# A hybrid decoder layer on eight cores: the convolution's last tap and the bf16 copy on POOL, in a planned order

## The chip, the cores and the metric

The kernel runs as one program on the 8 cores of one Trainium2 chip. Each core works on its own data; there is no exchange between the cores. The metric is the device time of one execution, in microseconds, on the slowest of the 8 cores. The profile is of one execution, on its slowest core (core 1).

## What is computed

One layer of a decoder on x of 4 x 4096 x 1024 float32: RMSNorm, one projection into q, k, v (attention) and u, g (recurrence), differential attention with 4 heads, an RG-LRU recurrence beside it, an output projection, and an MLP with squared ReLU. What the change touches is the recurrence's path:

```python
def causal_depthwise_conv(u, w, b):
    S = u.shape[1]
    up = jnp.pad(u, ((0, 0), (CONV_WIDTH - 1, 0), (0, 0)))
    out = b
    for k in range(CONV_WIDTH):
        out = out + up[:, k:k + S] * w[k]
    return out
...
    u = causal_depthwise_conv(lru_u, conv_w[l], conv_b[l])
    lru_out = rg_lru(u, w_rg[l], b_rg[l], w_ig[l], b_ig[l], lru_L[l]) * jax.nn.gelu(lru_g)
```

CONV_WIDTH is 4. rg_lru makes two gates by small block-diagonal matmuls from the convolved u (r and i), a decay a = exp(..r..), and the recurrence h = a*h + sqrt(1-a^2)*i*u over time, done by a scan instruction.

## The kernel before

Two cores share one batch element. Each core computes k, v, u and the recurrence for all 4096 positions of its element, but q, attention output, gate g, output projection and MLP only for its own half, 2048 positions (every second block of 128). Everything is held transposed: channels on the partitions, time along the free dimension.

**Stages.** (1) x comes in 8 chunks of 512 positions; ACT squares it (item `sq`), PE sums by a matmul with ones (`ones`), ACT makes 1/rms (`rt`), DVE scales (`h`). (2) Attention: 16 parts n (4 heads times 4 query blocks), each with two maps; 640 steps G in all. A step is one score matmul `S` (128 keys by 512 queries), half of an `exp` on ACT (one for two steps), and one `PV`. The projections k, q, v of a part run between the steps. (3) Beside it the recurrence: 8 rows r of 512 positions times 4 channel groups cg, 32 units i = 4r + cg. (4) The output projection `o` (into x1T) begins near the end of attention, then the MLP in 8 slices, the last norm and the stores.

**One unit of the recurrence**, by engine: PE `u` (8 matmuls, L798); DVE `ubcopy` (PSUM to ub, L1262); ACT `uc0` (tap 3: uc = ub*w3 + b, L1022); DVE `conv` (three more taps, each uc += ub[shifted]*w, L1274, then the bf16 copy ucb, L1279); PE `gr` and `gi` (one matmul each from ucb, L807); ACT `tanhr`, `tanhi`, `exps`; DVE `iiu` (L1284). When a row's four units are there, ACT makes the square root (`window`), DVE runs `scan` (a multiply L1298 and the scan L1303, four times), PE `g`, ACT and DVE the gate (`gsq`, `garg`, `gtanh`, `gate`).

**Order.** Each engine executes its list strictly in order, with semaphore waits ahead of an instruction. For PE, ACT and DVE the lists come from `plan()`: a list scheduler on the host that has a duration for each kind of item (`COST`), needs, and an aim in steps of attention (`at`). It always takes the engine that can start first, and there the item of the lowest `rank`. Constants steer it: `EARLY` (how many steps before its aim an item of PE goes ahead of the steps of attention), `AHEAD` (how far ahead of its aim an item may be placed at all), `LRU_FIRST` and `LRU_STEPS` (the first aim of the recurrence and the distance of its rows), `lead` (the aims of the 8 chunks of x). `plan()` gives each projection, gate or norm item one of two PSUM banks as well (`BANK_OF`); PE waits in `pe_bank` until the bank's last user has been read.

**POOL** casts weights to bf16 from three staging tiles `wst` (`pool_weights`): wgate and wu, wg, then for each head h = 1 to 3 its wqkv (8 pieces of 128 x 384, L640), and wout (16 pieces, L643). Between them it makes `rstd`, a power on 4 columns (L653), for each attention part; DVE's `attb` waits for it. Its order is written out by hand in `pool_program`:

```python
            pool_rstd(e, 0)
            pool_rstd(e, 1)
            pool_weights(e, *pieces_of("wgate"))
            pool_weights(e, *pieces_of("wu"))
            pool_rstd(e, 2)
            pool_weights(e, *pieces_of("wg"))
            for h in range(1, NH):
                pool_weights(e, *pieces_of("wqk", h))
                pool_rstd(e, 4 * h - 1)
```

There is one tile wqk_b for all heads, so a head's cast waits until the last q, k and v of the head before are projected, and the first k of the new head waits for the cast. All DMAs are issued by SP, the weights' each after the cast that frees its `wst` tile.

Of the kernel before, what the change touches and what calls it, by code (L numbers as in the profile page):

```python
# [17 lines left out]
NH = 4  # L18
# [74 lines left out]
def pieces_of(kind, a=None):  # L93
# [6 lines left out]
COST = {"k": ("PE", 0.87), "q": ("PE", 0.87), "v": ("PE", 0.94), "u": ("PE", 0.87), "g": ("PE", 0.9),  # L100
        "gr": ("PE", 0.22), "gi": ("PE", 0.22), "attT": ("PE", 0.3), "ones": ("PE", 0.87), "o": ("PE", 0.87),
        "onesE": ("PE", 0.87),
        "sq": ("ACT", 1.05), "consts": ("ACT", 1.5), "rt": ("ACT", 1.4), "uc0": ("ACT", 0.8), "tanhr": ("ACT", 0.68),
        "tanhi": ("ACT", 0.68), "exps": ("ACT", 1.5), "window": ("ACT", 4.65), "gsq": ("ACT", 0.6),
        "gtanh": ("ACT", 0.64), "sqE": ("ACT", 1.05), "rtE": ("ACT", 1.4),
        "po": ("DVE", 0.85), "ssq": ("DVE", 1.35), "attb": ("DVE", 1.1), "attTev": ("DVE", 0.43), "h": ("DVE", 1.24),
        "kev": ("DVE", 1.35), "qev": ("DVE", 1.35), "vev": ("DVE", 0.7), "ubcopy": ("DVE", 0.85),
        "conv": ("DVE", 3.05), "iiu": ("DVE", 0.7), "scan": ("DVE", 2.2), "garg": ("DVE", 0.69),
        "gate": ("DVE", 1.55), "oadd": ("DVE", 0.7), "hm": ("DVE", 1.3)}
LAG = 0.25  # L110
X_US = 1.9

EARLY = {"ones": 4, "gi": 16, "onesE": -2, "g": 2, "attT": 8, "k": -2, "o": -8, "v": -2, "gr": 16, "u": 2, "q": -2}
AHEAD = 109
LRU_STEPS = 51
LRU_FIRST = 84


def plan():
# [20 lines left out]

    end = [NSTART[n + 1] - 1 for n in range(16)]

    lead = [-60, -95, -34, -14, -32, -30, 2, 52]
    for c in range(8):
        before = XSLOT[c][1]
        for q in range(4):
# [14 lines left out]
    for n in range(16):  # L161
        h, I = n // 4, n % 4

        if I == 0:
            lo, hi = (NSTART[n - 1] + 36, NSTART[n] - 6) if n else (-36, -20)
        else:
            lo, hi = NSTART[n - 1] + 8 * I - 2, NSTART[n] + 8 * I - 4
        old = end[4 * ((n - 5) // 4) + 3] if n >= 5 else None
        if n % 4 == 0 and n:
            add(("cast", h), [("q", n - 1, 1), ("k", n - 1, 1, 1), ("v", n - 1, 1, 1), ("rstd", n - 2), ("wg",)], lo,  # L170
                7.0, "POOL")
        units = [("k", n, 0), ("v", n, 0), ("q", n), ("k", n, 1), ("v", n, 1)]
        if I:
            units = [("q", n), ("k", n, 0), ("v", n, 0), ("k", n, 1), ("v", n, 1)]
        for i, w in enumerate(units):
            g = w[2] if len(w) > 2 else 1
            at = lo + (hi - lo) * i / 4
            gone = None if n < 2 else ("S", end[n - 2]) if w[0] == "q" else ("PV", old) if old else None
            done = w + (1,)
            add(w + (0,), [("cast0", 0) if n == 0 else None, ("cast", h) if n or w[0] != "k" else None,  # L180
                           ("h", 2 * I + g, 1 if w[0] == "k" else 3), gone], at)
            add(done, [w + (0,), ("h", 2 * I + g, 3), ("cast", h)], at)
            if w[0] == "k":
                add(("kev", n, g), [done, ("S", old) if n >= 5 else None], at)
            elif w[0] == "v":
                add(("vev", n, g), [done, ("PV", old) if n >= 5 else None], at)
            else:
                add(("qev", n), [done, ("S", end[n - 2]) if n >= 2 else None], at)

    for G, (n, m, kb) in enumerate(STEPS):  # L190
# [15 lines left out]
            add(("po", n, m, int(kb == 8 * I + 7)), [("PV", G), ("attb", n - 1) if n and m == 0 else None], G, 0.85 + 0.2 * m)  # L206
        if m == 1 and kb == 8 * I + 7:
            add(("ssq", n), [("po", n, 1, 1), ("attT", n - 1) if n else None], G)
            add(("rstd", n), [("ssq", n), ("cast", (n + 1) // 4) if n % 4 == 3 and n < 15 else None], G, 1.15, "POOL")
            add(("attb", n), [("rstd", n)], G)  # L210
            if n < 15:
                add(("attT", n), [("attb", n)], G + 6)
                add(("attTev", n), [("attT", n)], G + 6)

    add(("wu",), [("x", 7, 3), ("rstd", 1)], NSTART[2], 10.0, "POOL")
    add(("wg",), [("wu",), ("rstd", 2)], NSTART[3], 9.0, "POOL")
    for r in range(8):
        for cg in range(4):
            i = 4 * r + cg
            at = LRU_FIRST + LRU_STEPS * (r + (0.0, 0, 0.25, 0.3)[cg])  # L220
            two("u", (i,), [("wu",), ("h", 7, 3), ("uc0", i - 2) if i >= 2 else None], at)
            add(("ubcopy", i), [("u", i, 1), ("conv", i - 2) if i >= 2 else None], at)
            add(("uc0", i), [("ubcopy", i), ("scan", i - 4) if r else None, ("h", 7, 3)], at)
            add(("conv", i), [("uc0", i), ("gi", i - 2) if i >= 2 else None], at)
            p = cg // 2
            add(("gr", i), [("conv", i)] + ([("scan", i - 4), ("gate", r - 1, p)] if r else []), at)
            add(("gi", i), [("gr", i), ("iiu", i - 2) if i >= 2 else None, ("gate", r - 1, i % 2) if r else None], at)
            add(("tanhr", i), [("gr", i)] + ([("scan", i - 4), ("gate", r - 1, p)] if r else []), at)
            add(("tanhi", i), [("gi", i), ("iiu", i - 2) if i >= 2 else None, ("gate", r - 1, i % 2) if r else None],
                at)  # L230
            add(("exps", i), [("tanhr", i), ("gate", r - 1, p) if r else None], at)
            add(("iiu", i), [("tanhi", i), ("conv", i)], at)
# [8 lines left out]
            add(("gtanh", r, p), [("garg", r, p)], at)  # L241
            add(("gate", r, p), [("gtanh", r, p), ("scan", 4 * r + 2 * p + 1)], at)

    add(("wo",), [("g", 7, 1, 1), ("u", 31, 1), ("rstd", 13)], 500, 18.0, "POOL")
    for I in range(3):
        add(("x1", I), [("q", 15, 1), ("v", 15, 1, 1), ("g", 7, 1, 1), ("wo",) if I == 0 else None], 560, 9.0, "DMA")
        for fc in range(8):
# [46 lines left out]
    def rank(item, t):  # L294

        name = item[0]
        if eng[item] == "PE":
            due = aim[item] - len(seen["S"])
            if name in ("S", "PV"):
                return (1, 0 if name == "S" else 1)  # L300
            return (0, due) if due <= EARLY.get(name, 0) else (2, due)
        if eng[item] == "ACT":
            if name == "exp":
                return (1, 0)
            early = 2 * len(seen["exp"]) - len(seen["PV"]) >= 1 and len(seen["S"]) - 2 * len(seen["exp"]) < 4
            return (0 if early else 2, aim[item])
        if eng[item] == "DVE":
            first = {"po": 0, "ubcopy": 2, "kev": 0, "vev": 0, "qev": 0, "attTev": 0, "conv": 4,
                     "iiu": 4, "scan": 4, "ssq": 1, "h": 1, "gate": 2, "garg": 0}
            return (first.get(name, 3), aim[item])  # L310
        return (0, aim[item])

# [37 lines left out]
def build_program():  # L350
# [31 lines left out]
    with ExitStack() as es:  # L382
# [272 lines left out]
        def pool_wqk0(e):  # L655
# [5 lines left out]
                                    op0=ALU.mult, op1=ALU.mult)  # L661
            i.then_inc(S["wqk0p"], 1)

        def pool_program(e):
            e.memset(ones_bf[:], 1.0)
            e.memset(epsc[:], EPS)
# [2 lines left out]
            e.memset(mhalf[:], -0.5)  # L669
            e.memset(Vr[:, :, :, 128:129], 1.0).then_inc(S["poolc"], 1)  # L670
            pool_wqk0(e)
            pool_rstd(e, 0)
            pool_rstd(e, 1)
            pool_weights(e, *pieces_of("wgate"))
            pool_weights(e, *pieces_of("wu"))
            pool_rstd(e, 2)
            pool_weights(e, *pieces_of("wg"))
            for h in range(1, NH):
                pool_weights(e, *pieces_of("wqk", h))
                pool_rstd(e, 4 * h - 1)  # L680
                pool_rstd(e, 4 * h)
                pool_rstd(e, 4 * h + 1)
                if h < 3:
                    pool_rstd(e, 4 * h + 2)
            pool_weights(e, *pieces_of("wo"))
            pool_rstd(e, 14)
            pool_weights(e, *pieces_of("wup", 0))
            pool_rstd(e, 15)
            pool_weights(e, pieces_of("wup", 1)[0], len(PIECES) - 1)
# [318 lines left out]
            e.wait_ge(S["ln"], c + 1)  # L1008
            e.activation(out=rt[c % 2][:], in_=rt[c % 2][:], func=AF.Exp, scale=-0.5).then_inc(S["rt"], 1)

        def act_uc0(e, i):

            r, cg = i // 4, i % 4
            if i == 0:
                e.wait_ge(S["h"], 32)
                e.wait_ge(S["dvec"], 4)
                e.wait_ge(S["poolc"], 2)
                e.preload_act_table_set(SET_EXP)
            e.wait_ge(S["ubcopy"], i + 1)
            if r > 0:  # L1020
                e.wait_ge(S["scan"], i - 3)
            e.activation(out=uc[cg], in_=ub[i % 2][:, 4:516], func=AF.Identity, bias=pcol(PC_CB + cg),  # L1022
                         scale=pcol(PC_CW + cg * 4 + 3)).then_inc(S["uc0"], 1)

        def act_tanhr(e, i):
            r, cg = i // 4, i % 4
            e.wait_ge(S["gr"], i + 1)
            if r > 0:
                e.wait_ge(S["scan"], i - 3)
# [59 lines left out]
        def act_work(e):  # L1089
            for name, *ix in ORDER["ACT"]:  # L1090
# [5 lines left out]
                    act_consts(e)  # L1096
                elif name == "rt":
                    act_rt(e, *ix)
                elif name == "uc0":
                    act_uc0(e, *ix)  # L1100
                elif name == "tanhr":
                    act_tanhr(e, *ix)
                elif name == "tanhi":
# [145 lines left out]
        def dve_ubcopy(e, i):  # L1249

            r, cg = i // 4, i % 4
            b = ub[i % 2]
            if r == 0:
                e.memset(b[:, 0:4], 0.0).then_inc(S["uhead"], 1)
            else:
# [8 lines left out]
        def dve_conv(e, i):  # L1264
# [314 lines left out]
```

## Time and profile before

| what | value |
|---|---|
| median of 3 runs (lowest, highest) | 1147.89 us (1147.24, 1148.96) |
| the profiled execution: its time | 1147.91 us |
| span of its slowest core (core 1) | 1146.9 us |
| spans of the 8 cores | 1141.3 to 1146.9 us |
| mean granted TensorE clock, by core | 0.979 to 0.989 |

The span is from the first to the last instruction of a core. Beside it lie 1.0 us of the execution's own time. Busy time of PE is modelled from matmuls in flight, so a PE that is busy is not always at its peak; PEld is the weight load beside it. "POOL" is GpSimd, "SP" the queue that issues DMAs.

### The profile page before, as it was taken

What the parts mean: (1) busy time and instruction counts of PE and PEld (TensorE: products, weight loads), DVE (VectorE), ACT (ScalarE), POOL (GpSimd) and SP (SyncE); (2) the same over time, 40 slices, a digit from 0 to 9 for tenths busy, and PEclk for the clock granted to TensorE, in tenths of its full rate; (3) what the DMA queues carried; (4) which work ended last, traced back from release to release, by engine and by line L of the source; (5) the groups of instructions that cost most, each with busy time, mean ns of one, the idle gap of its engine ahead of it and who ended that gap; (6) DMA issues with size and microseconds to landing.
All of it is one profiled execution on the core that took longest, in us unless ns stands there. A gap on an engine that the chain in (4) does not pass through costs nothing.

```text
span 1146.9 us, 22975 instructions; the slowest of 8 cores (1141.3 to 1146.9 us)
## 1 busy us (share of the span) xinstructions
PE 1059.8 (92%) x7464; PEld 590.2 (51%) x7464; DVE 690.7 (60%) x1375; ACT 592.0 (52%) x766; POOL 156.5 (14%) x216
## 2 busy tenths in 40 slices
PE   4889979999998999989999989999999999999993
PEld 1456556656665656656664534444444444444441
DVE  2777668987888888788534445433344344333465
ACT  3678878778887788877763433201310231023232
POOL 2001050000200000200302015301310221030000
PEclk7989999999999999999999999999999999999998
DMA  8861130000100000100548006502420332040036
GB/s 242 265 176 51 44 103 3 2 23 1 37 2 3 23 2 2 37 3 2 149 124 269 4 28 187 142 12 76 146 74 1 109 111 74 1 120 1 1 98 196
DMA packets 45858, 84.49 MB, mean 74 GB/s; under 512 B 4016, under 2 KB 8496, under 8 KB 45744
## 3 DMA queue, kind: packets, MB, share of 16 engines
q1 hardware_dynamic: 45744, 83.01, 24.8%
q8 instruction: 66, 1.08, 0.4%
q14 instruction: 48, 0.39, 0.1%
HBM read 74.61 MB, written 8.39 MB: 72 GB/s over the span
## 4 chain that ended last, share of the span: by engine, by line
PE 68%; DVE 16%; issue 6%; DMA 4%; ACT 2%; POOL 1%; DVEq 1%; SPq 1%; ACTq 0%; POOLq 0%
PE PS L908 18%; PE P L966 18%; PE PS L715 6%; PE P L735 6%; PE P L853 4%; PE P L785 4%; PE P L798 3%; PE P L759 3%; DVE area_l L1274 3%; DVE area_l L1303 2%; PE P L772 2%; DVE hT L1398 2%; DMA attn_mixT<-wqkv 1%; PE P L818 1%; DVE area_l L1298 1%
## 5 line engine op out<-in xcount | busy, mean ns | idle before, releaser
L1126 ACT ACTIVATE QT<-PS 128x512 f32<-128x512 f32 x128 | 76.1, 597 | 303.2 <-PE PS L908 297.0
L983 ACT ACTIVATE pt<-PS 128x1024 bf16<-128x1024 f32 (+2 forms) x197 | 171.4, 893 | 55.2 <-PE P L735 20.7
L715 PE MATMUL PS<-QT,KT 68*128 68x512 bf16 (+3 forms) x640 | 166.9, 348 | 12.1 <-ACT pt L983 8.2
L1448 DVE TENSOR_TENSOR hT<-P,hT 128x512 f32<-128x512 f32 x128 | 87.9, 691 | 120.3 <-PE P L966 120.3
L966 PE MATMUL P<-attn_mixT,Vr 128*128 128x512 bf16 x512 | 131.4, 379 | 2.1 <-DVE hT L1448 2.1
L966 PE MATMUL P<-lru_mixT,area_w 128*128 128x512 bf16 x512 | 131.4, 379 | 0.0
L983 ACT ACTIVATE attn_mixT<-PS 128x1024 bf16<-128x1024 f32 (+3 forms) x123 | 108.6, 898 | 17.8 <-PE PS L715 9.5
L908 PE MATMUL PS<-area_l,area_w 128*128 128x512 bf16 x512 | 111.2, 379 | 0.0
L735 PE MATMUL P<-Vr,pt 128*128 128x129 bf16 x1336 | 104.4, 220 | 1.8 <-DVE att L1183 1.0
L735 PEld LDWEIGHTS P<-Vr,pt 128*128 128x128 bf16 x1336 | 87.0, 97 | 25.5 <-issue 3.3
L1391 DVE SCALAR_TENSOR_TENSOR lru_mixT<-PS,QT 128x512 bf16<-128x512 f32 x64 | 44.2, 691 | 66.3 <-ACT QT L1126 66.3
L653 POOL TENSOR_TENSOR sm<-sm,mhalf 128x4 f32<-128x4 f32 x16 | 18.8, 1176 | 472.5 <-DVE sm L1200 472.5
L966 PEld LDWEIGHTS P<-attn_mixT,Vr 128*128 128x128 bf16 x512 | 50.0, 98 | 63.0 <-issue 3.1
L1391 DVE SCALAR_TENSOR_TENSOR attn_mixT<-PS,QT 128x512 bf16<-128x512 f32 x64 | 43.8, 690 | 64.0 <-ACT QT L1126 64.0
L966 PEld LDWEIGHTS P<-lru_mixT,area_w 128*128 128x128 bf16 x512 | 50.1, 98 | 60.4
L908 PEld LDWEIGHTS PS<-area_l,area_w 128*128 128x128 bf16 x512 | 50.1, 98 | 60.4
L715 PEld LDWEIGHTS PS<-QT,KT 68*128 68x128 bf16 x640 | 53.4, 98 | 53.3 <-issue 22.4
L1274 DVE SCALAR_TENSOR_TENSOR area_l<-area_l,pv 128x512 f32<-128x512 f32 x96 | 72.9, 759 | 6.8
L759 PE MATMUL P<-hT,wqk_b 128*128 128x512 bf16 x256 | 67.0, 396 | 10.2 <-DVE hT L1219 5.4
L785 PE MATMUL P<-wqk_b,hT 128*128 128x128 bf16 x1024 | 67.0, 224 | 6.6 <-DVE KT L1229 3.6
L785 PEld LDWEIGHTS P<-wqk_b,hT 128*128 128x128 bf16 x1024 | 61.9, 101 | 13.2 <-issue 11.1
L735 PE MATMUL P<-Vr,attn_mixT 128*128 128x129 bf16 x840 | 67.4, 220 | 0.4 <-DVE att L1186 0.4
(120 smaller groups left out, 1549.6 us busy)
## 6 DMA issues: line engine op xcount, KB each, us to landing
wst<-wup SPq DMA_DIRECT2D x64, 256.0 KB, 3.4
wst<-wdn SPq DMA_DIRECT2D x64, 256.0 KB, 3.2
area_l<-xf SPq DMA_DIRECT2D x20, 512.0 KB, 11.9
hT<-xo SPq DMA_DIRECT2D x4, 2048.0 KB, 14.2
yT<-hT SPq DMA_DIRECT2D x16, 512.0 KB, 5.2
wst<-wqkv SPq DMA_DIRECT2D x24, 192.0 KB, 2.6
lru_mixT<-xf SPq DMA_DIRECT2D x8, 512.0 KB, 11.4
wst<-wout SPq DMA_DIRECT2D x16, 256.0 KB, 3.5
```

Of the source, the lines that this page charges most:

```text
L715: i = e.matmul(out[:, col0:512], lhsT=kT, rhs=QT[0:68, n % 2, m, col0:512], start=True, stop=not diag)
L735: i = e.matmul(PO[qi // 2][:, qi % 2, :], lhsT=pt[PLACE[G // 2][0]][:, G % 2, qi * 128:(qi + 1) * 128], rhs=Vr[:, piece % NRING, kb % 8, : ...
L759: i = e.matmul(fill(("k", n, g))[:], lhsT=wqk_b[:, c, 128:256], rhs=hT[:, c, t0:t0 + 512], start=(c == 0), stop=(c == 7))
L785: i = e.matmul(fill(("v", n, g))[:, b * 128:(b + 1) * 128], lhsT=hT[:, c, t0:t0 + 128], rhs=wqk_b[:, c, 256:384], start=(c == 0), stop=(c ...
L853: i = e.matmul(fill(("o", I, fc))[:], lhsT=wo_b[:, kc, fc * 128:(fc + 1) * 128], rhs=mix, start=(kc == 0), stop=(kc == 7))
L908: i = e.matmul(P[ui % 4][:], lhsT=wup_of(s, c)[:, j * 128:(j + 1) * 128], rhs=hmT[:, c, tt * 512:(tt + 1) * 512], start=(c == 0), stop=(c ...
L966: i = e.matmul(P[4 + di % 4][:], lhsT=wdn_g[j // 4][:, j % 4, fc * 128:(fc + 1) * 128], rhs=actT[j // 4][:, j % 4, tt * 512:(tt + 1) * 512 ...
L983: e.activation(out=pt[place][:, :, col0:512], in_=PS[p % 2][:, :, col0:512], func=AF.Exp).then_inc(S["exp"], 1)
L1126: e.activation(out=sqm[ui % 2], in_=P[ui % 4][:], func=AF.Square).then_inc(S["upsq"], 1)
L1274: e.scalar_tensor_tensor(out=uc[cg], in0=b[:, 1 + k:513 + k], scalar=pcol(PC_CW + cg * 4 + k), in1=uc[cg], op0=ALU.mult, op1=ALU.add).then ...
L1391: e.scalar_tensor_tensor(out=actT[s][:, j, tt * 512:(tt + 1) * 512], in0=P[ui % 4][:], scalar=0.0, in1=sqm[ui % 2], op0=ALU.is_gt, op1=ALU ...
L1448: e.tensor_tensor(out=x1T[:, fc, tsl], in0=P[4 + di % 4][:], in1=x1T[:, fc, tsl], op=ALU.add).then_inc(S["x2add"], 1)
```

## The change

- `uc0`, the tap of the convolution that starts uc, goes from ACT (an activation) to POOL (a tensor_scalar from ub to uc).
- The bf16 copy of uc to ucb, the end of `conv` on DVE, becomes an item `ucb` of its own, a tensor_copy on POOL. `gr` then waits for it.
- POOL's order now comes from `plan()` (`pool_work`), up to rstd 14. The casts of wqkv and wout go there in four parts, so that other items can stand between the parts. The needs that tied rstd to casts and wu, wg to rstd 1 and 2 are gone.
- DVE waits in `ubcopy` for the last tap of the unit two before, and in `iiu` for that of its own unit (both were implied before).
- The planner's constants change: `EARLY`, `AHEAD` 109 to 145, `LRU_STEPS` 51 to 52, `lead`, the rank of ACT (other items go ahead of an exp only when two steps of exp results are in store, not one), and the rank of `oadd` on DVE. So the lists of PE, ACT and DVE and the PSUM banks may change everywhere up to the last planned item.

```diff
@@ -100,19 +100,19 @@
-        "sq": ("ACT", 1.05), "consts": ("ACT", 1.5), "rt": ("ACT", 1.4), "uc0": ("ACT", 0.8), "tanhr": ("ACT", 0.68),
+        "sq": ("ACT", 1.05), "consts": ("ACT", 1.5), "rt": ("ACT", 1.4), "uc0": ("POOL", 0.85), "ucb": ("POOL", 0.7), "tanhr": ("ACT", 0.68),
-        "conv": ("DVE", 3.05), "iiu": ("DVE", 0.7), "scan": ("DVE", 2.2), "garg": ("DVE", 0.69),
+        "conv": ("DVE", 2.5), "iiu": ("DVE", 0.7), "scan": ("DVE", 2.2), "garg": ("DVE", 0.69),
-EARLY = {"ones": 4, "gi": 16, "onesE": -2, "g": 2, "attT": 8, "k": -2, "o": -8, "v": -2, "gr": 16, "u": 2, "q": -2}
-AHEAD = 109
-LRU_STEPS = 51
+EARLY = {"ones": 16, "gi": 2, "onesE": 4, "g": 2, "attT": 16, "k": -2, "o": -8, "v": -2, "gr": -2, "u": 2, "q": -2}
+AHEAD = 145
+LRU_STEPS = 52
 LRU_FIRST = 84
...
-    lead = [-60, -95, -34, -14, -32, -30, 2, 52]
+    lead = [-64, -139, -38, -20, -42, -34, 12, 64]
...
         if n % 4 == 0 and n:
-            add(("cast", h), [("q", n - 1, 1), ("k", n - 1, 1, 1), ("v", n - 1, 1, 1), ("rstd", n - 2), ("wg",)], lo,
-                7.0, "POOL")
+            for part in range(4):
+                add(("cast", h, part) if part < 3 else ("cast", h),
+                    [("q", n - 1, 1), ("k", n - 1, 1, 1), ("v", n - 1, 1, 1), ("wg",),
+                     ("cast", h, part - 1) if part else None], lo, 1.75, "POOL")
...
-            add(("rstd", n), [("ssq", n), ("cast", (n + 1) // 4) if n % 4 == 3 and n < 15 else None], G, 1.15, "POOL")
+            add(("rstd", n), [("ssq", n)], G, 1.15, "POOL")
-    add(("wu",), [("x", 7, 3), ("rstd", 1)], NSTART[2], 10.0, "POOL")
-    add(("wg",), [("wu",), ("rstd", 2)], NSTART[3], 9.0, "POOL")
+    add(("wu",), [("x", 7, 3)], NSTART[2], 10.0, "POOL")
+    add(("wg",), [("wu",)], NSTART[3], 9.0, "POOL")
     for r in range(8):
...
             two("u", (i,), [("wu",), ("h", 7, 3), ("uc0", i - 2) if i >= 2 else None], at)
             add(("ubcopy", i), [("u", i, 1), ("conv", i - 2) if i >= 2 else None], at)
-            add(("uc0", i), [("ubcopy", i), ("scan", i - 4) if r else None, ("h", 7, 3)], at)
-            add(("conv", i), [("uc0", i), ("gi", i - 2) if i >= 2 else None], at)
+            add(("uc0", i), [("ubcopy", i), ("scan", i - 4) if r else None, ("h", 7, 3), ("wu",)], at)
+            add(("conv", i), [("uc0", i)], at)
+            add(("ucb", i), [("conv", i), ("gi", i - 2) if i >= 2 else None], at)
             p = cg // 2
-            add(("gr", i), [("conv", i)] + ([("scan", i - 4), ("gate", r - 1, p)] if r else []), at)
+            add(("gr", i), [("ucb", i)] + ([("scan", i - 4), ("gate", r - 1, p)] if r else []), at)
...
-    add(("wo",), [("g", 7, 1, 1), ("u", 31, 1), ("rstd", 13)], 500, 18.0, "POOL")
+    for part in range(4):
+        add(("wo", part) if part < 3 else ("wo",), [("g", 7, 1, 1), ("u", 31, 1), ("cast", 3),
+            ("wo", part - 1) if part else None], 500, 4.5, "POOL")
...
-            early = 2 * len(seen["exp"]) - len(seen["PV"]) >= 1 and len(seen["S"]) - 2 * len(seen["exp"]) < 4
+            early = 2 * len(seen["exp"]) - len(seen["PV"]) >= 2 and len(seen["S"]) - 2 * len(seen["exp"]) < 4
-            first = {"po": 0, "ubcopy": 2, "kev": 0, "vev": 0, "qev": 0, "attTev": 0, "conv": 4,
-                     "iiu": 4, "scan": 4, "ssq": 1, "h": 1, "gate": 2, "garg": 0}
+            first = {"po": 0, "ubcopy": 2, "kev": 0, "vev": 0, "qev": 0, "attTev": 0, "oadd": 1,
+                     "conv": 4, "iiu": 4, "scan": 4, "ssq": 1, "h": 1, "gate": 2, "garg": 0}
...
+        def pool_uc0(e, i):
+
+            r, cg = i // 4, i % 4
+            if i == 0:
+                e.wait_ge(S["h"], 32)
+            e.wait_ge(S["ubcopy"], i + 1)
+            if r > 0:
+                e.wait_ge(S["scan"], i - 3)
+            e.tensor_scalar(out=uc[cg], in0=ub[i % 2][:, 4:516], scalar1=pcol(PC_CW + cg * 4 + 3),
+                            scalar2=pcol(PC_CB + cg), op0=ALU.mult, op1=ALU.add).then_inc(S["uc0"], 1)
+
+        def pool_ucb(e, i):
+            e.wait_ge(S["conv"], 3 * i + 3)
+            if i >= 2:
+                e.wait_ge(S["gi"], i - 1)
+            e.tensor_copy(out=ucb[i % 2], in_=uc[i % 4]).then_inc(S["ucb"], 1)
+        def pool_part(e, kind, a, part):
+
+            lo, hi = pieces_of(kind, a)
+            step = (hi + 1 - lo) // 4
+            pool_weights(e, lo + part * step, lo + part * step + step - 1)
+
+        def pool_work(e):
+            for name, *ix in ORDER["POOL"]:
+                if name == "uc0":
+                    pool_uc0(e, *ix)
+                elif name == "ucb":
...
+                elif name == "wg":
+                    pool_weights(e, *pieces_of("wg"))
+                elif name == "wo":
+                    pool_part(e, "wo", None, ix[0] if ix else 3)
+                elif name == "cast" and ix[0] > 0:
+                    pool_part(e, "wqk", ix[0], ix[1] if len(ix) > 1 else 3)
...
             pool_wqk0(e)
-            pool_rstd(e, 0)
-            pool_rstd(e, 1)
-            pool_weights(e, *pieces_of("wgate"))
-            pool_weights(e, *pieces_of("wu"))
-            pool_rstd(e, 2)
-            pool_weights(e, *pieces_of("wg"))
-            for h in range(1, NH):
-                pool_weights(e, *pieces_of("wqk", h))
-                pool_rstd(e, 4 * h - 1)
-                pool_rstd(e, 4 * h)
-                pool_rstd(e, 4 * h + 1)
-                if h < 3:
-                    pool_rstd(e, 4 * h + 2)
-            pool_weights(e, *pieces_of("wo"))
-            pool_rstd(e, 14)
+            pool_work(e)
...
-        def act_uc0(e, i):
-
+        def act_tanhr(e, i):
             r, cg = i // 4, i % 4
             if i == 0:
-                e.wait_ge(S["h"], 32)
                 e.wait_ge(S["dvec"], 4)
                 e.wait_ge(S["poolc"], 2)
                 e.preload_act_table_set(SET_EXP)
-            e.wait_ge(S["ubcopy"], i + 1)
-            if r > 0:
-                e.wait_ge(S["scan"], i - 3)
-            e.activation(out=uc[cg], in_=ub[i % 2][:, 4:516], func=AF.Identity, bias=pcol(PC_CB + cg),
-                         scale=pcol(PC_CW + cg * 4 + 3)).then_inc(S["uc0"], 1)
-
-        def act_tanhr(e, i):
...
+            if i >= 2:
+                e.wait_ge(S["conv"], 3 * i - 3)
...
-            e.wait_ge(S["conv"], 3 * i + 3)
-            if i >= 2:
-                e.wait_ge(S["gi"], i - 1)
-            e.tensor_copy(out=ucb[i % 2], in_=uc[cg]).then_inc(S["ucb"], 1)
         def dve_iiu(e, i):
             r, cg = i // 4, i % 4
+            e.wait_ge(S["conv"], 3 * i + 3)
             e.wait_ge(S["tanhi"], i + 1)
```

## Rows read from the trace of the kernel before

**Rows 1.** The page: span, and busy time of each engine.

```profile
span 1146.9 us, 22975 instructions; the slowest of 8 cores (1141.3 to 1146.9 us)
...
PE 1059.8 (92%) x7464; PEld 590.2 (51%) x7464; DVE 690.7 (60%) x1375; ACT 592.0 (52%) x766; POOL 156.5 (14%) x216
```

**Rows 2.** Busy time in stretches: stretch, length, busy by engine, PEclk, DMA, GB/s.

```profile
60.00:110.00 50.00, 44.34 (x403) 28.99 (x402) 39.96 (x83) 37.60 (x46) 5.44 (x6) 0.93 0.42 113
110.00:560.00 450.00, 414.19 (x3896) 275.72 (x3894) 364.33 (x850) 360.38 (x456) 47.91 (x57) 0.99 0.09 25
560.00:655.00 95.00, 93.49 (x756) 55.64 (x754) 39.25 (x78) 53.20 (x61) 14.77 (x19) 1.00 0.47 145
...
700.00:1000.00 300.00, 300.00 (x1392) 135.99 (x1390) 120.92 (x176) 50.69 (x86) 58.84 (x91) 1.00 0.28 82
```

**Rows 3.** PE's waits, 110 to 560 us: total, times, longest (25 rows in all).

```profile
PE P L798 <- DVE area_l L1262: 3.8, 3, 1.4
PE PS L715 <- ACT attn_mixT L983: 3.7, 7, 1.7
PE P L785 <- DVE KT L1229: 3.6, 2, 2.6
PE PS L715 <- ACT pt L983: 3.6, 10, 0.7
PE P L759 <- POOL wqk_b L640: 2.7, 1, 2.7
...
PE P L807 <- DVE area_l L1279: 1.7, 2, 1.3
...
PE P L798 <- POOL area_w L637: 1.5, 1, 1.5
...
PE P L807 <- issue: 0.2, 1, 0.2
```

**Rows 4.** PE's waits, 60 to 110 us.

```profile
PE PS L715 <- ACT pt L983: 4.1, 1, 4.1
```

**Rows 5.** Groups by line, 55 to 560 us: busy, mean ns | idle before.

```profile
L1274 DVE SCALAR_TENSOR_TENSOR area_l<-area_l,pv 128x512 f32<-128x512 f32 x96 | 72.9, 759 | 6.8
...
L1022 ACT ACTIVATE area_l<-area_l,pv 128x512 f32<-128x512 f32 x32 | 25.8, 812 | 6.7 <-DVE area_l L1262 3.5 <-DVE area_l L1303 3.0
...
L640 POOL TENSOR_SCALAR wqk_b<-wst,pv 128x384 bf16<-128x384 f32 x24 | 19.4, 818 | 33.1 <-PE P L785 24.0 <-DMA wst<-wqkv 8.8
...
L1279 DVE CAST area_l<-area_l 128x512 bf16<-128x512 f32 x32 | 14.2, 442 | 5.4 <-DVE area_l L1274 5.2
...
L643 POOL CAST area_w<-wst 128x512 bf16<-128x512 f32 x6 | 3.6, 612 | 2.9 <-DMA wst<-wout 2.9
```

**Rows 6.** Three lines alone: ns shortest/median/longest, first and last start.

```profile
L637 POOL TENSOR_SCALAR area_w<-wst,pv x16: 691/692/1117, 107.0 to 156.0; 128x512 bf16<-128x512 f32 x16
...
L1274 DVE SCALAR_TENSOR_TENSOR area_l<-area_l,pv x96: 739/750/1080, 123.7 to 519.4; 128x512 f32<-128x512 f32 x96
...
L660 POOL TENSOR_SCALAR wqk_b<-attn_mixT,pv x4: 578/1592/2597, 21.3 to 27.0; 128x384 bf16<-128x384 f32 x4
```

**Rows 7.** Timeline of POOL and DVE, 146 to 151 us: start, length.

```profile
146.44 3.03 POOL L637 TENSOR_SCALAR area_w<-wst,pv 128x512 bf16<-128x512 f32 x3
...
145.96 2.95 DVE L1274 SCALAR_TENSOR_TENSOR area_l<-area_l,pv 128x512 f32<-128x512 f32 x3
149.09 0.67 DVE L1279 CAST area_l<-area_l 128x512 bf16<-128x512 f32 x1 [0.17 <-DVE area_l L1274]
```

**Rows 8.** Timeline of POOL and PE: last casts of wqkv 3 and wout, first users.

```profile
471.13 0.95 POOL L640 TENSOR_SCALAR wqk_b<-wst,pv 128x384 bf16<-128x384 f32 x1 [1.52 <-DMA wst<-wqkv]
...
472.28 1.03 PE L759 MATMUL P<-hT,wqk_b 128*128 128x512 bf16 x4
...
572.10 1.24 POOL L643 CAST area_w<-wst 128x512 bf16<-128x512 f32 x2 [1.71 <-DMA wst<-wout]
...
596.54 1.02 PE L853 MATMUL P<-attn_mixT,area_w 128*128 128x512 bf16 x4 [0.18 <-issue]
```

More of the change, by code:

```diff
@@ L662, in pool_wqk0 @@
             i.then_inc(S["wqk0p"], 1)
+        def pool_uc0(e, i):
[21 more added lines that the diff above has]
+                elif name == "ucb":
+                    pool_ucb(e, *ix)
+                elif name == "rstd" and ix[0] < 15:
+                    pool_rstd(e, *ix)
+                elif name == "wu":
+                    pool_weights(e, *pieces_of("wgate"))
+                    pool_weights(e, *pieces_of("wu"))
+                elif name == "wg":
[4 more added lines that the diff above has]
+                    pool_part(e, "wqk", ix[0], ix[1] if len(ix) > 1 else 3)
         def pool_program(e):
@@ L1018, in act_uc0 @@
                 e.preload_act_table_set(SET_EXP)
-            e.wait_ge(S["ubcopy"], i + 1)
-            if r > 0:
-                e.wait_ge(S["scan"], i - 3)
-            e.activation(out=uc[cg], in_=ub[i % 2][:, 4:516], func=AF.Identity, bias=pcol(PC_CB + cg),
-                         scale=pcol(PC_CW + cg * 4 + 3)).then_inc(S["uc0"], 1)
-        def act_tanhr(e, i):
-            r, cg = i // 4, i % 4
             e.wait_ge(S["gr"], i + 1)
@@ L1098, in act_work @@
                     act_rt(e, *ix)
-                elif name == "uc0":
-                    act_uc0(e, *ix)
                 elif name == "tanhr":
```

## The prediction

> **What bounds the kernel now.** I read the page first: PE is busy for 1059.8 of 1146.9 us, no other engine for more than 60% [rows 1]. PE's idle time, 87 us, is all that a change to the other engines can win. The stretches say where it lies [rows 2]. From 700 to 1000 us PE is never idle, and from 560 to 655 us for 1.5 us. From 60 to 110 us it is idle for 5.7 us, and from 110 to 560 us, where the recurrence runs beside attention, for 450 - 414.2 = 35.8 us. DVE is busy there for 81% and ACT for 80%: nothing is full, but PE's list is in a fixed order, and it stops where another engine's item comes later than the planner thought. So the third view was PE's waits from 110 to 560 us, 25 rows with 34.2 us [rows 3]. By who came last: DVE 19.4 us in many small waits (a PSUM bank not yet emptied, or ucb not yet there), ACT 8.6 us (scores waiting for an exp), POOL 4.6 us, the rest unexplained issue. From 60 to 110 us one wait for an exp has 4.1 us [rows 4].
>
> The sum is made against the profiled execution, 1147.91 us, of which 1146.9 us are the span; the median of the runs, 1147.89 us, is the same for this purpose. A difference under 0.2% (2.3 us) can't be told from none.
>
> **ACT loses uc0.** 32 activations by 812 ns are 25.8 us [rows 5]. ACT is busy 360.4 us of the 450 us; it becomes about 335. Its idle time grows from 90 to 115 us, and an exp is late less often. It can give back at most its 8.6 us of PE's waits, at least nothing; I take a third, **-3 us**. The new rank of ACT (other items ahead of an exp only with two steps in store) aims at the wait of 4.1 us before 110 us [rows 4]: between -4 and +2, since the other items come later for it; I take **-2 us**.
>
> **DVE loses the bf16 copy, and gets POOL's company.** Removed: 32 copies by 442 ns, 14.2 us, and 5.2 of the 5.4 us that DVE stood waiting for its own last tap before them [rows 5]; together 19.4 us. Added: POOL and DVE hold each other up. At 145.96 us three taps of the convolution take 2.95 us while POOL runs three casts of 128 x 512, and the copy after them takes 0.67 us [rows 7]; the mean of a unit's three taps with the idle time before them is (72.9 + 6.8) / 32 = 2.49 us, and of a copy 0.44 [rows 5]. That is 0.46 + 0.23 = 0.69 us for three POOL instructions, 0.23 us each. The change adds 64 POOL instructions that read SBUF, 32 taps and 32 copies. Lower bound: nothing (POOL's work falls where DVE reads PSUM). Upper bound: each costs the 330 ns by which the slowest tap stands over the median [rows 6], 21 us. I take the pair that is of the same kinds and size, 64 x 0.23 = 14.7 us. So DVE nets 19.4 - 14.7 = 5 us, a bit over 1% of its 364 us. Of its 19.4 us of PE's waits I take **-3 us**; between -8 and +7.
>
> The Trainium skill ("SBUF — State Buffer", section "Who interferes with whom") says that a DVE instruction with two SBUF inputs and a GpSimd instruction that reads SBUF take the same read interface by an exclusive lock, and the second blocks until the first is through. All three taps, `iiu`, the multiply and the scan are of that kind. The trace agrees in kind, though a tap stretched by 0.33 us at most lost less than one whole POOL instruction (691 ns alone) [rows 6]. By the rule at its full length DVE's loss would be three times my term; that is rival D.
>
> **POOL gets 64 instructions.** Alone, a tap like the cast with a multiply takes 691 ns [rows 6], the copy like the cast of wout 612 [rows 5]: 32 x 1.30 = 42 us. The nearest row for how contention stretches them is L640, 818 ns in the mean; its kind takes 578 ns alone [rows 5, 6], 1.4 times. So 59 us; with its 48 us of now [rows 2] POOL is busy for a quarter of the stretch, no bound. It is latency that counts: uc0 takes about 0.95 us instead of 0.81, and ucb comes from another engine, with two hand-overs, each taken like DVE's own (5.4 us / 32 = 0.17), and 0.85 us instead of 0.17 + 0.44. PE waited for ucb for only 1.7 us [rows 3], since `gr` stands some steps behind, and now it is planned even later (its EARLY goes from 16 to -2). Behind a POOL that waits for conv stand rstd and the weight casts, and DVE's attb and PE's attT behind rstd. I take **+2 us**; between 0 and 32 x (0.34 + 0.85 - 0.61) = 19, if every unit's lateness reached PE.
>
> **Casts in quarters, and needs dropped.** wu and wg no longer wait for an rstd: PE's waits of 1.5 us for the last piece of wu and of 2.7 us for the cast of head 1, which began late behind wg, should go: **-4 us**, between -4.2 and 0. Against it: the cast for head 3 ends at 472.08 us, and PE's first use is at 472.28 [rows 8]. There is 0.2 us of slack, so POOL items let in between the quarters come straight onto PE, unless the planner has moved that k. The same 8 pieces, 8 DMAs of SP and 3 staging tiles are in play, so a pause between quarters stops SP's next loads too. Two items by 0.95 us, in one or two of three heads: **+2 us**, between 0 and 6.
>
> **The end of the recurrence.** Its rows are 52 steps apart instead of 51, 8 steps later at the end. The taps' starts run over 396 us for seven rows and a bit [rows 6], about 1.06 us a step: 8 us later. The casts of wout end at 573.3 us and their first user starts at 596.5 [rows 8]; the loads of x1 follow them on SP and stand between, so the cover is under 23 us. Cost nothing; if the cover is gone, each us by which the first user is late counts in full. The new aims of the x chunks (`lead`) move norm work about before 110 us: chunk 7 up to 12 steps later, while the recurrence's first tap runs at 123.7 us [rows 6]; I count nothing, and 2 us either way.
>
> Sum: -3 - 2 - 3 + 2 - 4 + 2 = -8 us, so **1140 us**.
>
> **Rivals.** (A) *POOL's pace ends on DVE and PE: slower.* DVE runs in order, so conv i waits for POOL's uc0 with everything behind it (bank evacuations, po). Beside long two-input DVE instructions POOL's taps took 1592 ns in the median [rows 6], against 812 on ACT: 32 x 0.76 = 24 us of lateness, half of it hidden, 12 us; with the 21 us of stretched DVE instructions and 19.4 removed DVE is 14 us worse. PE takes all of it, keeping 9 us of the other gains: +5, 1153 us. It decides from a mean POOL tap over some 1.1 us. For it: the planner reckons 0.85 us and knows nothing of contention. Against: the list has slack, and DVE is idle for a fifth of the time.
> (B) *No change.* PE's waits come from the planner's errors anywhere; a new list has other, equally many waits, and what is won at one place is lost at the next: 1148 us. For it: the 25 small rows, none over 3.8 us.
> (C) *More is won.* With ACT and POOL early everywhere, their 13.2 us go, the 4.1 us too, and 19.4 of DVE's shrink by a half while the new costs stay at 4: 8.6 + 4.6 + 4.1 + 9.7 - 4 = 23 at most; I give 15, 1133 us.
> (D) *Full blocking.* Each of the 64 POOL instructions stops DVE for its whole length: 32 x 0.69 + 32 x 0.61 = 42 us, 23 us more than DVE sheds. DVE's idle time of 86 us hides about half: 1147.9 + 12 = 1160 us. Against it: the slowest of 96 taps lost only 0.33 us [rows 6]. The port rule of the Trainium skill named above is the reason to list it.
> That the change doesn't do what it says is unlikely: the instructions themselves move by the diff.
>
> **Numbers.** The forecast (1136 to 1145.6 us) has 0.40, C 0.16, B 0.19, A and the lost cover together 0.21, D 0.04. Faster 0.56, same 0.19, slower 0.25. The range is 1131 to 1153 us: it takes in C's centre and A's. Faster cases hold most of it, so the likeliest one's own range is 1136 to 1146.
>
> **What the profile after would show.** Right: PE's idle time from 110 to 560 us falls to about 29 us; ACT's busy time there to 335; taps of DVE at 0.80 us or so in the mean; POOL's uc0 under 1.1 us; no wait for wu, and short ones for wqkv. Wrong: DVE long idle ahead of its taps with POOL as releaser; taps over 0.86 us; PE waiting for ucb by over 5 us; the first `o` matmul pushed behind 600 us. If all steps are seen and the time stays, B is right.

## The result, and the profile after

The changed kernel takes 1155.03 us (median of 6 runs, 1153.82 to 1156.07) against 1148.29 us before (6 runs): a ratio of 1.0059, 95% interval 1.0046 to 1.0072, or 6.7 us slower. The forecast was 1140 us, faster. The sum had the wrong sign, and the time lies above the range. Some executions of every kernel run slower, with a lower granted clock on half of the cores, and the ratios here and below leave them out while the medians don't: for e11 the two disagree, and the ratio counts.

The page of the changed kernel, its span and busy times:

```profile
span 1153.2 us, 23037 instructions; the slowest of 8 cores (1143.4 to 1153.2 us)
...
PE 1064.4 (92%) x7464; PEld 594.2 (52%) x7464; DVE 681.6 (59%) x1343; ACT 569.6 (49%) x734; POOL 205.3 (18%) x280
```

Against [rows 1], DVE and ACT do less, by 9.1 and 22.4 us, and POOL 48.8 us more. PE is busy for 4.6 us more with the same matmuls, and idle for 88.8 instead of 87.1 us. These are the slowest cores of two executions; as a mean of the six cores whose profile has all 7464 matmuls, PE is busy for 1063.2 us against 1062.1, so most of the 4.6 us is the difference between cores. The same stretches as in [rows 2]:

```profile
60.00:110.00 50.00, 39.18 (x342) 25.87 (x341) 34.01 (x65) 32.09 (x40) 13.15 (x13) 0.90 0.53 158
110.00:560.00 450.00, 414.85 (x3876) 276.67 (x3874) 353.61 (x815) 336.79 (x423) 85.40 (x107) 0.98 0.06 17
560.00:655.00 95.00, 92.72 (x776) 56.93 (x777) 42.54 (x93) 57.25 (x66) 17.64 (x26) 1.00 0.49 156
```

From 60 to 110 us PE lost 5.2 us more than before. The long stretch is idle for 35.2 us, as before; but it should have been 29. PE's waits, first from 60 to 110 us, then from 110 to 560 us (29 rows there):

```profile
PE PS L747 <- ACT pt L1015: 5.4, 1, 5.4
PE P L860 <- DVE attb L1226: 5.1, 1, 5.1
```

```profile
PE P L860 <- DVE attb L1226: 6.2, 2, 5.8
PE P L839 <- ACT area_l L1052: 2.1, 3, 1.2
PE PS L747 <- ACT attn_mixT L1015: 1.9, 3, 1.1
PE P L830 <- DVE area_l L1284: 1.8, 1, 1.8
...
PE P L791 <- POOL wqk_b L645: 0.7, 1, 0.7
...
PE P L839 <- POOL area_l L684: 0.5, 1, 0.5
```

Two waits stand out, 5.1 and 5.8 us, both of the transpose `attT` (L860) for DVE's `attb`. Before, the same waits were short, again first from 60 to 110 us, then from 110 to 560 us:

```profile
PE P L828 <- DVE attb L1206: 1.2, 1, 1.2
```

```profile
PE P L828 <- DVE attb L1206: 1.4, 2, 1.0
```

DVE isn't their cause: attb waits for rstd, on POOL. POOL's timeline (start, length, idle before):

```profile
84.86 2.03 POOL L638 CAST wgate_b<-wst 128x512 bf16<-128x512 f32 x2 [57.47 <-DMA wst<-wgate]
...
98.57 0.69 POOL L642 TENSOR_SCALAR area_w<-wst,pv 128x512 bf16<-128x512 f32 x1 [0.67 <-DMA wst<-wu]
99.23 1.02 POOL L658 TENSOR_TENSOR sm<-sm,mhalf 128x4 f32<-128x4 f32 x1
107.34 0.69 POOL L642 TENSOR_SCALAR area_w<-wst,pv 128x512 bf16<-128x512 f32 x1 [7.09 <-DMA wst<-wg]
...
118.14 0.69 POOL L642 TENSOR_SCALAR area_w<-wst,pv 128x512 bf16<-128x512 f32 x1 [1.59 <-DMA wst<-wg]
118.79 1.02 POOL L658 TENSOR_TENSOR sm<-sm,mhalf 128x4 f32<-128x4 f32 x1
```

And on DVE the end of each rstd's input (L1220), then attb with what it stood waiting for:

```profile
84.54 0.17 DVE L1220 TENSOR_SCALAR sm<-sm 128x4 f32<-128x4 f32 x1
...
100.37 1.14 DVE L1226 SCALAR_TENSOR_TENSOR attb<-att,sm,pv 128x128 bf16<-128x128 f32 x4 [5.62 <-POOL sm L658]
...
111.64 0.47 DVE L1220 TENSOR_SCALAR sm<-sm 128x4 f32<-128x4 f32 x1
...
119.92 1.14 DVE L1226 SCALAR_TENSOR_TENSOR attb<-att,sm,pv 128x128 bf16<-128x128 f32 x4 [5.29 <-POOL sm L658]
```

POOL's list is now: wu, rstd 0, wg, rstd 1. Before, rstd 0 and 1 ran as soon as DVE had their input, and the casts came behind them:

```profile
84.18 1.90 POOL L653 TENSOR_TENSOR sm<-sm,mhalf 128x4 f32<-128x4 f32 x1 [56.61 <-DVE sm L1200]
104.85 1.01 POOL L653 TENSOR_TENSOR sm<-sm,mhalf 128x4 f32<-128x4 f32 x1 [18.78 <-DVE sm L1200]
105.81 1.23 POOL L633 CAST wgate_b<-wst 128x512 bf16<-128x512 f32 x2
```

The planner dated the cast of wu from the load of x chunk 7 and gave it 10 us. On the chip POOL stood until 84.86 us for the load of wgate, then worked through the pieces until 99.2 us, many of them behind their loads, and rstd 0, whose input was there at 84.7 us, sat behind. The second time it was wg until 118.8 us, with the input there at 112.1 us. DVE waits in order, so its list stood too, and PE's. The stall has a second price, in PE's clock (stretches of 5 us of the changed kernel, PEclk is the third figure from the end):

```profile
115.00:120.00 5.00, 0.36 (x3) 0.08 (x1) 0.08 (x1) 1.55 (x2) 3.21 (x5) 0.86 0.49 139
120.00:125.00 5.00, 3.79 (x28) 3.16 (x29) 1.49 (x5) 0.98 (x2) 0.00 (x0) 0.50 0.12 37
```

After the idle time PE ran at half its clock (1.2 instead of 2.4 GHz) from 120 to 125 us; in the kernel before, PEclk was 1.00 in both stretches. After the first stall it was 0.66 from 100 to 105 us.

### The profile page after: what moved, and what is told of

It is laid out like the page before. It is cut to its first block, busy times and chain, and to the rows that moved or that the text cites. A ratio compares the mean times of both kernels' runs of the same rounds, so it can differ in the third digit from the quotient of the medians.

```text
span 1153.2 us, 23037 instructions; the slowest of 8 cores (1143.4 to 1153.2 us)
## 1 busy us (share of the span) xinstructions
PE 1064.4 (92%) x7464; PEld 594.2 (52%) x7464; DVE 681.6 (59%) x1343; ACT 569.6 (49%) x734; POOL 205.3 (18%) x280
## 4 chain that ended last, share of the span: by engine, by line
PE 68%; DVE 15%; issue 6%; DMA 4%; ACT 3%; POOL 2%; SPq 1%; DVEq 1%; ACTq 0%; POOLq 0%
PE P L998 18%; PE PS L940 18%; PE PS L747 6%; PE P L767 6%; PE P L885 5%; PE P L817 4%; PE P L830 3%; PE P L791 3%; DVE area_l L1322 2%; DVE hT L1417 2%; PE P L804 1%; DVE area_l L1296 1%; PE P L850 1%; DMA attn_mixT<-wqkv 1%; DVE area_l L1317 1%
## 5 line engine op out<-in xcount | busy, mean ns | idle before, releaser
L1015 ACT ACTIVATE pt<-PS 128x1024 bf16<-128x1024 f32 (+2 forms) x197 | 170.6, 892 | 74.8 <-PE PS L751 26.6
L747 PE MATMUL PS<-QT,KT 68*128 68x512 bf16 (+3 forms) x640 | 166.8, 349 | 10.5 <-ACT pt L1015 8.1
L767 PE MATMUL P<-Vr,pt 128*128 128x129 bf16 x1336 | 108.2, 223 | 2.5 <-DVE att L1206 2.3
L791 PE MATMUL P<-hT,wqk_b 128*128 128x512 bf16 x256 | 64.9, 390 | 10.5 <-DVE hT L1239 5.6
L940 PE MATMUL PS<-area_l,KT 128*128 128x512 bf16 x256 | 65.7, 379 | 1.7 <-DVE attn_mixT L1410 1.7
```

The lines of the kernel that those rows point to most:

```text
L747: i = e.matmul(out[:, col0:512], lhsT=kT, rhs=QT[0:68, n % 2, m, col0:512], start=True, stop=not diag)
L767: i = e.matmul(PO[qi // 2][:, qi % 2, :], lhsT=pt[PLACE[G // 2][0]][:, G % 2, qi * 128:(qi + 1) * 128], rhs=Vr[:, piece % NRING, kb % 8, : ...
L791: i = e.matmul(fill(("k", n, g))[:], lhsT=wqk_b[:, c, 128:256], rhs=hT[:, c, t0:t0 + 512], start=(c == 0), stop=(c == 7))
L940: i = e.matmul(P[ui % 4][:], lhsT=wup_of(s, c)[:, j * 128:(j + 1) * 128], rhs=hmT[:, c, tt * 512:(tt + 1) * 512], start=(c == 0), stop=(c ...
L1015: e.activation(out=pt[place][:, :, col0:512], in_=PS[p % 2][:, :, col0:512], func=AF.Exp).then_inc(S["exp"], 1)
```

## The experiments

All ratios are to the kernel before on the same chip, with 95% intervals.

**e1, e2, e9: the order of POOL's first items.** e1 edits the list alone:

```diff
+_pool = [x for x in ORDER["POOL"] if x not in (("rstd", 0), ("rstd", 1))]
+_pool.insert(_pool.index(("wu",)), ("rstd", 0))
+_pool.insert(_pool.index(("wg",)), ("rstd", 1))
```

> The changed kernel with one edit: in POOL's list rstd 0 stands ahead of the cast of wu, and rstd 1 ahead of the cast of wg; every other list and the banks are as in the changed kernel. Theory 1 (a cast that POOL stands in, waiting for its DMA, holds back rstd, attb, attT and PE): PE's two waits for attb (5.1 and 5.8 us) go, and the slow TensorE clock after them; 11 to 14 us less than the changed kernel, 1141 to 1144 us, a ratio to the kernel before of 0.993 to 0.997. Theory 2 (the 64 new instructions on POOL and their contention with DVE are what costs): the waits only move, 1150 to 1155 us. Theory 3 (the new constants made worse lists for PE, ACT and DVE): at most the two waits go but others stay, 1148 to 1152 us.

Measured: 1143.3 us, ratio 0.9956 (0.9943 to 0.9969). PE's waits from 60 to 200 us, and POOL's timeline:

```profile
PE PS L751 <- ACT pt L1019: 5.7, 3, 5.2
PE P L843 <- ACT area_l L1056: 1.8, 2, 1.2
PE P L864 <- DVE attb L1230: 1.4, 1, 1.4
```

```profile
84.33 1.03 POOL L662 TENSOR_TENSOR sm<-sm,mhalf 128x4 f32<-128x4 f32 x1 [56.97 <-DVE sm L1224]
85.32 1.32 POOL L642 CAST wgate_b<-wst 128x512 bf16<-128x512 f32 x2
...
106.06 1.02 POOL L662 TENSOR_TENSOR sm<-sm,mhalf 128x4 f32<-128x4 f32 x1 [5.00 <-DVE sm L1224]
```

Two one-microsecond instructions put ahead of two casts are worth 0.0103, or 11.8 us. The casts began only 0.5 us later. As means over the cores, PE's waits for DVE in the whole span fell from 42.7 to 34.6 us, and PE was busy for 2.4 us less: 10.5 of the 11.8 us. From 110 to 560 us PE is now idle for 31.6 us. e2 does the opposite in the kernel before, where no work has moved:

```diff
-            pool_rstd(e, 0)
-            pool_rstd(e, 1)
             pool_weights(e, *pieces_of("wgate"))
             pool_weights(e, *pieces_of("wu"))
-            pool_rstd(e, 2)
+            pool_rstd(e, 0)
             pool_weights(e, *pieces_of("wg"))
+            pool_rstd(e, 1)
+            pool_rstd(e, 2)
```

> The kernel before with POOL's list in the changed kernel's early order: wgate and wu, rstd 0, wg, rstd 1, rstd 2. No work moves between engines. Theory 1: two waits of PE for attb of 5 to 6 us each and a lowered clock after them, 1157 to 1162 us, a ratio of 1.008 to 1.012. Theories 2 and 3: near the kernel before, 1148 to 1151 us, since nothing of what they blame is there.

Measured: 1160.72 us, ratio 1.0102 (1.0088 to 1.0116), and the two waits with it:

```profile
PE P L828 <- DVE attb L1206: 9.6, 2, 5.0
```

The theory held both ways, at the same size (11.7 us slower here, 11.8 us faster in e1). e9 moves rstd 0 alone.

> The changed kernel with rstd 0 alone ahead of wu; rstd 1 stays behind wg. Theory 1: the first wait of PE for attb (5.1 us) goes and the second (5.8 us, with its low clock after) stays: about half of the 12 us between e1 and the changed kernel, 1148 to 1151 us.

Measured: 1150.05 us, ratio 1.0015 (1.0006 to 1.0024): the first stall costs 5 us, the second, with more of the lowered clock, 7. That is as expected.

**e3, e4: the constants alone, and the needs put back.** e3 is the kernel before with the changed `EARLY`, `AHEAD`, `LRU_STEPS`, `lead` and ranks. e4 is the changed kernel with

```diff
-    add(("wu",), [("x", 7, 3)], NSTART[2], 10.0, "POOL")
-    add(("wg",), [("wu",)], NSTART[3], 9.0, "POOL")
+    add(("wu",), [("x", 7, 3), ("rstd", 1)], NSTART[2], 10.0, "POOL")
+    add(("wg",), [("wu",), ("rstd", 2)], NSTART[3], 9.0, "POOL")
```

> The kernel before with the changed kernel's planner constants alone (EARLY, AHEAD, LRU_STEPS, lead, the rank of ACT and of oadd), uc0 on ACT and the copy on DVE, POOL's written-out list. Theory 3: 1151 us or more. Theories 1 and 2: within 3 us of the kernel before either way, 1145 to 1151 us, since PE's many small waits move but keep their sum of some 35 us between 110 and 560 us.

Measured: 1164.51 us, ratio 1.0139 (1.0123 to 1.0155). Theories 1 and 2 missed. Theory 3 fits: in lists planned for the old division of work, the constants cost 16 us. Whether they cost anything in the changed kernel's own lists is what e7 asks below.

> The changed kernel with the two dropped needs put back in the planner (wu needs rstd 1, wg needs rstd 2), all lists planned anew. Theory 1: no wait of PE for attb over 2 us before 200 us; but uc0 and ucb of the first units now stand behind the casts of wu and wg, and the cast of head 1 behind them, so 2 to 5 us come back at 150 to 170 us; 1143 to 1148 us. Theory 2: 1150 us or more.

Measured: 1183.72 us, ratio 1.0305 (1.029 to 1.032). Theory 1, mine, missed by over 35 us. Theory 2 said only "1150 us or more", which the time fits, but e1 and e2 had refuted it. Each input changes the whole list, so "undo one need" isn't a small edit to a planned kernel. In e4 the early stalls are gone, but one of the same kind came at the other end: the recurrence ended later (its last scan began at 569.6 us, in e1 at 544.4), and rstd 14 stood behind the casts of wout, each waiting for its load. POOL, then PE:

```profile
598.44 0.61 POOL L648 CAST area_w<-wst 128x512 bf16<-128x512 f32 x1 [0.87 <-DMA wst<-wout]
599.01 1.01 POOL L658 TENSOR_TENSOR sm<-sm,mhalf 128x4 f32<-128x4 f32 x1
```

```profile
601.42 0.59 PE L860 MATMUL P<-cb_sb,attb 128*128 128x128 bf16 x4 [9.07 <-DVE attb L1226]
```

e3 has it too, 5.8 us at 610 us. That is 9.1 of the 35 us that e4 lost and 5.8 of e3's 16. Means over the cores say where the rest lies. In both, PE is busy for some 9 us longer than before with the same matmuls (1071.4 and 1071.0 us against 1062.1; the granted clock of the cores is 0.966 to 0.982 instead of 0.979 to 0.989). PE's waits for DVE, the 9.1 us among them, are 56.8 us in e4 against 34.2 before, and its waits for ACT in e3 29.1 against 23.5. Which constant brings them stays open. So from here on the lists were held fixed.

**e5, e6, e7: the moved work, one part at a time, in e1's lists.** The items go from POOL's list to the old engine's, at the times that the planner had for them:

```diff
+    for item in [x for x in ORDER["POOL"] if x[0] == name]:
+        ORDER["POOL"].remove(item)
+        t = DONE[item] - COSTS[item]
+        at = [k for k, x in enumerate(ORDER[eng]) if DONE.get(x, 0.0) - COSTS.get(x, 0.0) > t]
+        ORDER[eng].insert(at[0] if at else len(ORDER[eng]), item)
```

> e1 (1143.3 us) with the 32 bf16 copies back on DVE, put into DVE's list at the times that the planner had for them; all else as in e1. Theory R (what e1 wins over the kernel before comes from DVE and ACT having less to do): 1 to 3 us above e1, 1144 to 1147 us. Theory L (it comes from the new lists and constants as such): within 1 us of e1.

> e1 with the 32 first taps back on ACT, at the planner's times; the copies stay on POOL. Theory R: 2 to 4 us above e1 (ACT busy 25.8 us more beside attention), 1145 to 1148 us. Theory L: within 1 us of e1.

> e1 with taps on ACT and copies on DVE, so that no work is moved and only lists, banks, needs and constants are those of e1. Theory R: the sum of e5 and e6, 1147 to 1151 us, no gain left over the kernel before. Theory L: 1142 to 1145 us.

| | taps (uc0) on | copies (ucb) on | ratio | 95% interval |
|---|---|---|---|---|
| e1 | POOL | POOL | 0.9956 | 0.9943 to 0.9969 |
| e5 | POOL | DVE | 1.0011 | 1.0001 to 1.0020 |
| e6 | ACT | POOL | 0.9937 | 0.9922 to 0.9951 |
| e7 | ACT | DVE | 0.9987 | 0.9978 to 0.9996 |

The copies on POOL win 6.3 us (e5 to e1) or 5.7 us (e7 to e6). The taps on POOL *lose* 2.2 us (e6 to e1, whose intervals overlap a little) or 2.8 us (e7 to e5, whose intervals don't). The lists, needs and constants alone, in e7, win 1.5 us, so they don't explain the changed kernel's loss. Neither theory was right as a whole: R has the right sign for the copies, at half their size or less, and the wrong sign for the taps; L fits none of the three. The stretch from 110 to 560 us, first e1, then e6:

```profile
110.00:560.00 450.00, 418.37 (x3931) 278.62 (x3932) 358.32 (x822) 339.46 (x426) 88.35 (x115) 0.99 0.07 20
```

```profile
110.00:560.00 450.00, 416.45 (x3902) 281.03 (x3950) 355.48 (x826) 362.58 (x461) 59.03 (x82) 0.99 0.07 21
```

(The profile of e6 lacks 110 of PE's matmuls, so its PE figure is too low.) With the taps back, ACT is busy for 23 us more, and PE's waits put down to ACT there hardly change: 7.2 us in e1, 6.7 us in e6, as means over the cores. ACT's work was hidden. But DVE is busy for 3.2 us less over the whole span with no taps on POOL (681.5 against 678.3), and PE's waits put down to DVE fall from 19.8 to 17.5 us, which is the size of the gain. The same sum covers the copies: with them back on DVE (e5) PE's waits for DVE there rise from 19.8 to 26.6 us. That the taps' contention with DVE is what lengthens the waits is the likeliest reading, but no run separates it from their later hand-over; against the hand-over, DVE stood for 1.5 us for taps from POOL in e1 and for 1.7 us for taps from ACT in e6.

**e8: the contention alone.** e1 with a further copy after each of POOL's 64 items, into a tile that nothing reads:

```diff
+            e.tensor_copy(out=scr[:], in_=hT[:, 0, 0:400]).then_inc(S["scr"], 1)
```

> e1 with 64 more POOL copies (128x400 bf16, from hT to a scratch tile that nothing reads), one after each uc0 and each ucb: the contention of 64 POOL instructions with DVE, and a POOL that is free later, alone. The prediction's price (0.23 us of DVE each): DVE's busy time 12 to 15 us above e1's 682, the time 3 us or more above e1. The price that e1 itself suggests (its DVE is 8.4 us below the kernel before, where 14.2 us of copies went, so under 0.1 us each): DVE's busy time 2 to 7 us above, the time within 2 us of e1.

Measured: 1151.07 us, ratio 1.0030 (1.0019 to 1.0040), 8.5 us above e1. DVE's busy time rose by 4.8 us, to 687.1: 0.075 us for each added instruction, a third of my price (6.1 us as a mean over the cores, 0.10 us each). POOL took 703 ns for each of them:

```profile
L700 POOL COPY scr<-hT 128x400 bf16<-128x400 bf16 x64 | 45.0, 703 | 0.0
```

So the price per instruction for DVE is small, as the second expectation had it, and the price in time is not, which it missed. Beside the blocked DVE it holds a POOL that comes some 0.7 us later to its next tap, copy or rstd each time. PE's waits put down to POOL from 110 to 560 us rise by only 1.6 us as a mean over the cores, those put down to DVE by 5.2. How much of the 5.2 us is blocked DVE and how much is DVE and PE behind a late POOL, the run doesn't separate.

**e10, e11: quarters, and the fastest.** e10 is e1 with each head's four parts together; e11 is e10 with the taps on ACT.

```diff
+for _h in range(1, NH):
+    for _part in range(3):
+        _pool.remove(("cast", _h, _part))
+        _pool.insert(_pool.index(("cast", _h)), ("cast", _h, _part))
```

> e1 with the four parts of each head's cast together in POOL's list (ucb 15 and ucb 27, which stood between parts, now ahead of the cast's first part or behind it). The prediction's +2 us for parts let in on PE's path: 1 to 2 us below e1's 1143.3. If quarters matter to nobody here, since only two copies stand between parts: within 1 us of e1.

> e10 with the first taps back on ACT (the pair e1 and e6 once more, on one chip and with whole casts). If the first taps on POOL cost 2 us, as e1 against e6 and e5 against e7 say: 1 to 3 us below e10, 1139 to 1143 us, the fastest of all. If that was noise: within 1 us of e10.

Measured: e10 1145.2 us, 0.9965 (0.9954 to 0.9977), not to be told from e1. e11 0.9930 (0.9913 to 0.9947), 4.0 us below e10 by the ratios, which confirms the loss by the taps. e11's ratio puts it at about 1140 us, below both kernels; it and e6 are the fastest here, and their intervals overlap.

**e12: only the copies moved, in the kernel before.** Its lists, banks and constants stay; POOL gets the copies at the planner's end of each conv.

> The kernel before, its lists, banks and constants unchanged, with the copy alone on POOL at the planner's end of each conv; wg and the heads' casts in four parts so that copies can stand between. If what the copies win (6 us from e5 to e1, 5 us from e7 to e6) is DVE's relief: 1142 to 1145 us without any new constant. If it hangs on lists planned for it: 1147 to 1150 us.

Measured: 1142.83 us, ratio 0.9960 (0.9948 to 0.9972). The copies bring their gain, 4.6 us, without any new constant; wg and the heads' casts stood in four parts for it. From 110 to 560 us PE's waits for DVE fell from 19.5 to 11.8 us as means over the cores, and those for POOL rose from 3.5 to 7.8: part of DVE's relief comes back as waiting for POOL.

## Why the prediction was wrong

**The step that failed** is "casts in quarters, and needs dropped": wu and wg no longer waiting for an rstd was booked at -4 us, bounded by -4.2 and 0. Of the two waits named there, that for wu did go, and that for wqkv shrank from 2.7 to 0.7 us. But a dropped need also lets the cast stand *ahead* of the rstd in an in-order list, and I didn't turn the question round. It cost 11.8 us (e1; e2 has the same from the other side). The text even had the chain rstd, attb, attT, but asked only who stands behind a POOL that waits for conv. No rival named it: rival A put the loss on uc0's pace and contention. The side was A's, the mechanism was not: POOL's mean tap took 0.91 us, under the 1.1 us from which A was to decide, and DVE stood only 1.5 us for taps. A's price was also misread: the 1592 ns in [rows 6] are casts of 128 x 384 at 21 to 27 us, not taps. Rival D is refuted as well by e8: 0.075 us of DVE for a POOL instruction of 0.70.

The Trainium skill ("SBUF — State Buffer", section "Who interferes with whom") says that a DVE instruction with two SBUF inputs contends with a GpSimd instruction that reads SBUF. The traces agree in kind: with POOL's taps moved to ACT (e1 to e6), DVE's conv taps went from 759 to 749 ns in the mean. The size is small, and the mean didn't move at all from the kernel before to the changed one (759 ns in both), where 0.80 us was forecast. A whole instruction blocked each time is not what these runs average to.

**Term by term**, as e1 to e12 measured them:
- ACT loses uc0, -3 us: wrong sign. Between +2.2 and +4.0 us for taps that leave ACT and stand on POOL, since PE's waits for ACT didn't follow ACT's load.
- DVE loses the copy, -3 us, and POOL's latency, +2 us: measured together for the copies -4.6 to -6.3 us. The contention term of 14.7 us inside them was mis-sized: DVE's busy time fell by 9.1 where 14.2 of copies left, so 64 instructions added 5.1 us, 0.08 each. The single overlap of [rows 7] that I priced it from was a bad one, with POOL's three casts running back to back inside three taps.
- Quarters on PE's path, +2 us: nothing that can be measured (e10).
- The new rank of ACT, -2 us: the wait for an exp before 110 us is 5.4 us instead of 4.1; no run changes the rank alone. The other constants were counted at nothing; all constants together, in lists planned for POOL's items, are worth some -1.5 us (e7), and +16 us in lists planned for the kernel before's division of work (e3).
- The end of the recurrence, nothing: right for the changed kernel. The first `o` matmul came at 601.4 us, past the 600 us that were to be a sign of being wrong, but in e1 it came at 589.9, so that sign was the two stalls' delay handed on. In e4, rstd 14 did stand behind the casts of wout.

With rstd in its old place the change measures -5.1 us where I had -8 (e1). The rest of the sum came out that near by luck: the copies won more than was forecast, and the taps lost where a gain was.

## What to carry to other kernels

When a need is dropped or an order handed to a planner, ask for each short item on a critical chain what long item may now stand ahead of it in the in-order queue, above all one that waits for DMAs inside. A planner that dates a cast from its first need and doesn't know its loads will put it there. Before moving work off an engine, look at whether the bound engine's waits on it are many because it is busy or because of order: here 26 us off ACT and onto POOL won nothing, 14 us off DVE brought 5 to 6 us. And hold the lists fixed when parts of a planned change are tested alone: two needs put back into the planner made a kernel 2.5% slower than the changed one (e4).

## What I had not expected of the hardware

After the second stall (PE busy 0.36 of 5 us) TensorE ran at a granted clock of 0.50 for the next 5 us, and with the stalls PE was 2.4 us busier over the span than in e1 with the same matmuls (1063.2 against 1060.8 us, means over the cores); part of the 11.8 us is this. POOL's instructions suffered from DVE far more than the other way round: the cast of 128x512 with a multiply, which takes 691 ns alone, took 784 in the mean before and 1002 after, when it ran earlier, beside the scaling of x. The mean hides a few long ones: half took 692 ns or less, and the longest, 3.10 us from 89.10 us on, ran beside two scalings that took 2.35 us from 89.29 us on. DVE lost about 0.08 to 0.10 us for each instruction of POOL.
